# Indexer logits in a two-group encoder step: heads ordered as neighbours, issued in pairs into four PSUM banks

## What was changed

The pieces of a tile that has two parts are ordered part by part, so that neighbours in the list are always two heads of the same part, on the two row halves. Bursts hold an even number of pieces (two or four instead of three or four; the mean of 3.5 per unit stays). The pieces go into four PSUM banks in turn, and only every second piece waits, for the ReLU of the pieces two to four places before the pair to be done. ScalarE reads from the same four banks; its own buffers and the GpSimd adds stay as they are. The table of VectorE's items takes 0.85 instead of 1.7 ns of TensorE time per column of a piece: with it, 259 of the 586 items are placed behind projection units instead of 299, and 327 instead of 287 behind attention steps.

```diff
@@ -68,8 +68,8 @@
-    for _h in range(8):
-        for _i, (_c, _w) in enumerate(_parts):
+    for _i, (_c, _w) in enumerate(_parts):
+        for _h in range(8):
             PIECES.append((_t, _h, _c, _w, _h == 7 and _i == len(_parts) - 1))
@@ -111,7 +111,7 @@
 def pieces_by(u):
-    return min(len(PIECES), max(0, (u - FIRST_PIECE_UNIT + 1) * 7 // 2))
+    return min(len(PIECES), max(0, (u - FIRST_PIECE_UNIT + 1) * 7 // 4 * 2))
@@ -218,7 +218,7 @@
         made = [PIECES[i][3] for i in range(pieces_by(u - 1), pieces_by(u))]
-        pe_time = 10 * width + sum(1.7 * w for w in made)
+        pe_time = 10 * width + sum(0.85 * w for w in made)
@@ -868,11 +868,11 @@
-            if i >= 2:
-                pe.wait_ge(piece_relu, i - 1)
+            if i >= 4 and i % 2 == 0:
+                pe.wait_ge(piece_relu, i - 2)
             r = 64 * (h % 2)
             k0 = (1024 if t == 0 else 0) + c
-            pe.matmul(bank(4 + i % 2)[:, 0:w], iqT[r:r + 64, TOPK_TILES.index(t), h // 2, :],
+            pe.matmul(bank(4 + i % 4)[:, 0:w], iqT[r:r + 64, TOPK_TILES.index(t), h // 2, :],
                       ikT[r:r + 64, k0:k0 + w], start=True, stop=True).then_inc(piece_mm, 1)
@@ -1255,7 +1255,7 @@
-                        act.activation(relu_o[:, i % 2, 0:w], bank(4 + i % 2)[:, 0:w], ACT.Relu).then_inc(piece_relu, 1)
+                        act.activation(relu_o[:, i % 2, 0:w], bank(4 + i % 4)[:, 0:w], ACT.Relu).then_inc(piece_relu, 1)
```

## What the kernel has to compute

```python
def dsa_attention(q, iq, iw, k, v, ik, q_pos, k_pos, topk):
    rel = jax.nn.relu(jnp.einsum('btnd,bsd->btns', iq.astype(jnp.float32), ik.astype(jnp.float32)))
    score = jnp.einsum('btns,btn->bts', rel, iw.astype(jnp.float32))
    admissible = (k_pos[None, :] // CHUNK) <= (q_pos[:, None] // CHUNK)
    score = jnp.where(admissible[None], score, -jnp.inf)
    sel_score, sel = lax.top_k(score, topk)
    ...
```

## Baseline

| | |
|---|---|
| median of 3 runs | 2938.79 us (2937.99 to 2939.99) |
| the profiled execution | 2941.39 us, span 2939.5 us |
| TensorE matmul | 2728.8 us busy, 93% of the span |
| VectorE | 1316.4 us busy, 45% |
| ScalarE | 932.4 us busy, 32% |
| GpSimd | 826.9 us busy, 28% |

### Its profile

How to read it: one execution, slowest core, us unless ns; L and a number is a source line. 1 busy time by engine, 2 the same in 40 slices (tenths; PEclk the granted TensorE clock), 3 DMA queues, 4 the chain that set the end, 5 groups by cost and what they waited for, 6 DMA issues and landing times. The chain is left out here.

```text
span 2939.5 us, 44414 instructions
## 1 busy us (share of the span) xinstructions
PE 2728.8 (93%) x16695; PEld 2469.9 (84%) x16695; DVE 1316.4 (45%) x2840; ACT 932.4 (32%) x2105; POOL 826.9 (28%) x886
## 2 busy tenths in 40 slices
PE   4899997788899999999999989799999999999998
PEld 3666684566699899999999978578989999999998
DVE  6438998888433122222222265684412222222223
ACT  3345505566722211111111151595221111111110
POOL 7577721000022322222222067312222222222220
PEclk8999997899999999999999999999999999999999
DMA  4211132011211211111111013201011111111111
GB/s 135 71 37 58 56 127 93 28 39 33 76 44 30 65 50 44 43 43 43 44 45 50 14 59 102 72 28 44 29 44 44 44 43 44 43 44 44 44 44 61
DMA packets 90945, 154.56 MB, mean 53 GB/s; under 512 B 12240, under 2 KB 27472, under 8 KB 90640
## 3 DMA queue, kind: packets, MB, share of 16 engines
q1 hardware_dynamic: 72832, 128.74, 14.1%
q10 hardware_dynamic: 17936, 23.35, 2.3%
HBM read 127.13 MB, written 24.92 MB: 52 GB/s over the span
## 5 line engine op out<-in xcount | busy, mean ns | idle before, releaser
L813 PE MATMUL s_banks<-act_hi,ring_hi 128*128 128x352 f32 (+1 forms) x2496 | 825.1, 331 | 25.8 <-POOL ring_lo L1550 16.3
L815 PE MATMUL s_banks<-act_hi,ring_lo 128*128 128x352 f32 (+1 forms) x2496 | 818.4, 328 | 0.0
L814 PE MATMUL s_banks<-act_lo,ring_hi 128*128 128x352 f32 (+1 forms) x2496 | 818.0, 328 | 0.0
L1550 POOL TENSOR_TENSOR ring_lo<-raw,ring_hi 128x512 fp32r<-128x512 f32 x264 | 334.9, 1301 | 1232.8 <-ACT ring_hi L1380 1231.3
L813 PEld LDWEIGHTS s_banks<-act_hi,ring_hi 128*128 128x128 f32 x2496 | 471.5, 189 | 29.0 <-POOL ring_lo L1550 16.0
L814 PEld LDWEIGHTS s_banks<-act_lo,ring_hi 128*128 128x128 f32 x2496 | 473.4, 190 | 8.2 <-issue 7.6
L815 PEld LDWEIGHTS s_banks<-act_hi,ring_lo 128*128 128x128 f32 x2496 | 471.6, 189 | 0.0
L1950 DVE TENSOR_TENSOR silu_out<-silu_out,s_banks 128x384 f32<-128x384 f32 x132 | 70.2, 532 | 866.5 <-ACT silu_out L1394 866.4
L1961 DVE TENSOR_TENSOR xT<-xT,bank 128x352 f32<-128x352 f32 (+1 forms) x480 | 253.2, 531 | 191.9 <-PE bank L815 191.9
L1394 ACT ACTIVATE silu_out<-s_banks 128x384 f32<-128x384 f32 x132 | 62.5, 474 | 800.8 <-PE s_banks L815 800.7
L815 PE MATMUL bank<-hT_hi,ring_lo 128*128 128x352 f32 (+1 forms) x960 | 313.6, 327 | 0.0
(11 more groups left out here) (162 smaller groups left out, 3836.9 us busy)
## 6 DMA issues: line engine op xcount, KB each, us to landing
raw<-in_w_up SPq DMA_DIRECT2D x176, 256.0 KB, 3.0
raw<-in_w_down SPq DMA_DIRECT2D x88, 256.0 KB, 3.3
raw<-in_w_even SPq DMA_DIRECT2D x40, 256.0 KB, 2.7
raw<-in_w_out SPq DMA_DIRECT2D x32, 256.0 KB, 3.0
scratch_cq<-p_out ACTq DMA_DIRECT2D x18, 256.0 KB, 2.0
q_tok<-scratch_cq SPq DMA_DIRECT2D x9, 512.0 KB, 3.4
xT<-in_xT SPq DMA_DIRECT2D x8, 544.0 KB, 5.2
out_yT<-xT SPq DMA_DIRECT2D x8, 544.0 KB, 2.7
```

Of the source, the lines that this page charges most:

```text
L813: pe.matmul(out, w_hi, x_hi, start=first, stop=False)
L814: pe.matmul(out, w_hi, x_lo, start=False, stop=False)
L815: return pe.matmul(out, w_lo, x_hi, start=False, stop=last)
L1550: pool.tensor_tensor(ring_lo[:, sl + k, :], raw[:, k % 4, :], ring_hi[:, sl + k, :].bitcast(F32), ALU.subtract).then_inc(lo_done, 1)
```

## Expected

While pieces run, TensorE was taken to bound the kernel, its idle time nearly all for ScalarE's ReLU. 33 us less there and 12 us more in the attention made 21 us faster: 2918 us, range 2902 to 2931.

## Timing with the edit

Faster: a run takes 0.77% less time than it did.

The changed kernel takes 2914.83 us (median of 6 runs, 2906.48 to 2919.63), the kernel before 2938.39 us: a ratio of 0.9923, 95% interval 0.9905 to 0.9942, so about 23 us less. The profiled executions are 2910.7 us long after and 2939.5 us before.

The account below looks back on a forecast made before the run.

Parts of the forecast that it names:

- The gain while pieces run: From 116 to 365 us: 43 us less at the most, 10 us taken off, so 33 us gained.
- 48 pairs at 43 us: Pieces' stretch: all pairs at the first pair's price, scaled by width, about 43 us against 86 us of pieces and idle.
- four pieces' 4.17 us: Bursts at 512 columns: 4.17 us where neighbours are one head, against 1.13 us for two heads on two halves.
- The 10 us taken off for GpSimd: Pieces 448 or 512 wide: GpSimd's adds and the buffers behind them hold ScalarE and the second pair, losing 10 us.
- The 12 us that the attention was to pay for 40 moved items: Attention: VectorE's items moved from the projection are roughly 20 us; half to two thirds, some 12 us, reach the end time.
- The sum: Whole kernel: 33 us less while pieces run, 12 us more in the attention, 21 us faster, 2918 us.
- The rival: Pieces gain only some 15 us, attention pays all 20 us, about 2944 us; no own chance (within 0.2% 0.10, slower 0.05).

## Afterwards

### Why the forecast of 2918 us was near, and which of its steps was wrong

**The main cause.** The kernel became faster by 0.8% because TensorE no longer waits inside a burst of pieces for ScalarE to read the piece two before; a pair now waits for the pieces four and three places ahead of its first one, which belong to an earlier burst. With four PSUM banks instead of two as the only edit, the old kernel took 2920.5 us (ratio 0.9942, 0.9915 to 0.997), and the last piece started 27 us earlier, of the 33 us that the whole change brings there. The new order with two banks and the old wait took 2943.4 us (ratio 1.0018, 0.9994 to 1.0042): no gain. Two things come of an unbroken burst. The waits in it go, and pieces on the two row halves run side by side. With all pieces on one half, and the banks and the wait as changed, the last piece still started 20 us earlier than before the change (6 us of that are the projection's own matmuls, at a mean granted clock of 1.00 against 0.97); the row halves brought the other 13 us.

**The gain while pieces run, forecast at 33 us: measured 33.2, but the step behind it was misread.** The forecast priced 48 pairs at 43 us in all, and the pieces now keep TensorE busy for 43.1 us. That the sum met the 33.2 us so closely is partly luck: pieces and the idle time before them fell by 30.1 us (86.2 to 56.1), and the other 3 us lie in the projection's own matmuls up to the last piece (160 to 157 us busy), which the change does not touch.

The forecast took four pieces' 4.17 us to be long because neighbours in the list were two parts of one head. That was wrong. With four banks and the old order, the same four pieces took 1.99 us, as long as in the new order, and the kernel took 2918.6 us (ratio 0.9923, as after the whole change). With two banks and the new order, the four took 4.17 us as before. The kernel before had already such a burst: here the first two pieces are of two heads, on two halves (1.13 us together), and the end still comes 4.17 us after the start.

```profile
341.25 1.13 PE L875 MATMUL bank<-ikT,iqT 64*128 64x512 f32 x4
343.06 2.36 PE L875 MATMUL bank<-ikT,iqT 64*128 64x512 f32 x4 [0.68 <-ACT relu_o L1258]
```

What made them long was the wait inside the burst. The weight loads of the old kernel show it in the burst of one head's neighbours (timeline, start and length, idle time before and what ended it):

```profile
322.91 0.29 PEld L875 LDWEIGHTS bank<-ikT,iqT 64*128 64x128 f32 x2 [0.35 <-issue]
...
324.72 0.29 PEld L875 LDWEIGHTS bank<-ikT,iqT 64*128 64x128 f32 x2 [0.66 <-ACT relu_o L1258]
...
325.96 0.29 PEld L875 LDWEIGHTS bank<-ikT,iqT 64*128 64x128 f32 x2 [0.94 <-ACT relu_o L1258]
```

The weight load of the third piece waits for the first ReLU, that of the fourth for the second. When the third, which is on the other half, is let go at 324.72, the first two are all but done (they take 1.98 us from 322.91), so nothing is left to run beside it. TensorE's matmul rows show this burst as 4.17 us of unbroken work, and the 14.0 us of idle time in them leave such waits out. While pieces ran, their weight loads waited 38.0 us for ScalarE, of which the matmul rows show 12.4 as idle time; after the change it was 17.2 us, of which they show 13.0.

**The 10 us taken off for GpSimd: right in kind and nearly in size, not in place.** The forecast had the pieces without any idle time before them, and then 10 us back for GpSimd's adds, where pieces are 448 or 512 wide. Measured: 13.0 us idle before pieces, in seven waits. Five at 448 and 512 columns make 5.0 us; the two longest, 8.0 us together, come at 320 and 384, in these rows of the changed kernel's timeline:

```profile
187.74 0.81 PE L875 MATMUL bank<-ikT,iqT 64*128 64x320 f32 x4
193.33 1.44 PE L875 MATMUL bank<-ikT,iqT 64*128 64x320 f32 x4 [4.78 <-ACT relu_o L1258]
...
226.66 1.65 PE L875 MATMUL bank<-ikT,iqT 64*128 64x384 f32 x4 [3.17 <-ACT relu_o L1258]
```

ScalarE's rows ahead of them had waited for GpSimd:

```profile
192.39 0.56 ACT L1264 ACTIVATE score<-relu_o,idx_w 128x320 f32<-128x320 f32 x1 [4.90 <-POOL score L1516]
...
225.73 0.56 ACT L1264 ACTIVATE relu_w<-relu_o,idx_w 128x320 f32<-128x320 f32 x1 [4.95 <-POOL score L1516]
```

GpSimd was late with its add (L1516) because other work of its own stood ahead of it, as before the first of the two:

```profile
186.85 2.03 POOL L1495 TENSOR_TENSOR head_rstd<-head_rstd,neg_half 128x8 f32<-128x8 f32 x1
...
189.81 1.27 POOL L571 TENSOR_TENSOR ring_lo<-raw,ring_hi 128x512 fp32r<-128x512 f32 x1
191.03 2.68 POOL L1516 TENSOR_TENSOR score<-score,relu_w 128x512 f32<-128x512 f32 x2
```

So the chain is GpSimd's add, ScalarE's second buffer, the ReLU, the second pair. Both waits were followed by a slow stretch: the granted clock was 0.50 (1.2 GHz) from 191.9 to 198.7 us and from 226.1 to 232.9 us, TensorE having been idle since 188.6 and 223.5, and the pair at 193.33 took 1.44 us where the pair of the same width ahead of the wait had taken 0.81. The four banks take out the short wait on the ReLU; the ring of two buffers behind ScalarE and GpSimd's order of work set the long ones that remain. The better the bursts, the more of it shows: 0.4 us idle with one row half, 5.6 with both halves in the old order, 13.0 in the new.

**The 12 us that the attention was to pay for 40 moved items: the mis-sized term.** The attention took 354.1 us before and 353.6 after, but TensorE's part of it ran at a mean granted clock of 0.91 before (291.3 us busy) and of 0.92 after (285.1 us). Over all traces of this study the attention took 349.6, 351.9 and 354.1 us with 287 items behind its steps (mean 351.9), and 353.6, 353.6, 355.0, 355.1 and 359.7 us with 327 (mean 355.4). The 3.5 us between the means are less than either group's own spread, and the clock is part of that spread. At a mean of 0.92 stand the 351.9 us of the old kernel with four banks alone and 287 items,

```profile
430.30:782.20 351.90, 287.12 (x2508) 203.21 (x2506) 280.23 (x725) 224.97 (x527) 12.05 (x19) 0.92 0.14 46
```

against 353.6 to 355.1 us with 327 items in four traces; at 0.91, the 354.1 us of the old kernel against 359.7 us. So 40 items cost the attention some 2 to 6 us, by an estimate from these few traces, and not 12. The size of the work was right (20 us forecast, VectorE 17 us busier). The error was to read "VectorE 229 of 265 us busy, TensorE 217" as a stage that pays for half of what is added. The waits say more than the shares: VectorE itself stood 45.6 us waiting for TensorE's products in this stage before the change, and 30.1 us after it. With only the item table changed, the old kernel took 2939.8 us (ratio 1.001, 0.9989 to 1.0031); with only the table put back, the changed kernel took 2921.3 us, not the 2903 us that 12 us in the attention would have made of it, and its last piece started 10.5 us later.

**The sum.** The trace of the changed kernel is 31.6 us ahead when the output projection starts, where the forecast had 21. The medians lie 23.6 us apart (17 to 28 us by the interval): behind the attention the traces lose 2.8 us, and the profiled pair, 28.8 us apart, is 5.2 us further apart than the medians, while the old kernel's own runs spread from 2924.7 to 2955.1 us. So the forecast of 21 us came out this near partly by luck: its term for the attention was 6 to 10 us too large, and most of that does not show in the medians.

**The rival, that GpSimd's adds bound the shorter bursts and the attention pays in full, ending at 2944 us,** held in neither half: the pieces' stretch became 33.2 us shorter and not 15, with 13.0 us of idle time left in it, and the attention paid some 2 to 6 us and not 20.

**The two row halves.** Four pieces of 512 columns take 1.99 us on two halves and 3.70 us on one. The Trainium skill, "TensorEngine Tiling (Array Packing)", section "Key Properties", says that different tiles of the array can load weights and multiply in parallel; the traces agree with these two numbers.

### What to carry to other kernels

Before a list is reordered so that small matmuls pair up, see whether the engine may run them together at all: a wait between them, on a buffer of the same burst, undoes any order, and its place is in the rows of the weight loads, not in those of the matmuls. Give a burst as many PSUM banks as it has pieces and let its wait look back to the burst before. And price work that moves to another stage by the waits of the engine that gets it, not by its share of busy time.

### What the runs showed of the hardware that was not expected

With four banks and the old order, two pieces on one row half, followed by two on the other, took no longer than two on one half alone: 1.99 us for four against 1.98 us for two, and the next unit started 1.92 us after the burst began. With all four on one half it started 3.63 us after. So the second half's pieces did not start only when the first half's last piece did: at 3.70 / 4 = 0.93 us a piece, that order would have taken three slots, 2.8 us. The weight loads show when they started (two records to a piece). First the burst on both halves in the old order, then the one with all pieces on one half:

```profile
313.84 0.31 PEld L875 LDWEIGHTS bank<-ikT,iqT 64*128 64x128 f32 x4 [0.35 <-issue]
314.38 0.20 PEld L875 LDWEIGHTS bank<-ikT,iqT 64*128 64x128 f32 x2 [0.23 <-issue]
314.81 0.20 PEld L875 LDWEIGHTS bank<-ikT,iqT 64*128 64x128 f32 x2 [0.23 <-issue]
```

```profile
322.51 0.29 PEld L875 LDWEIGHTS bank<-ikT,iqT 64*128 64x128 f32 x2 [0.35 <-issue]
323.04 0.19 PEld L875 LDWEIGHTS bank<-ikT,iqT 64*128 64x128 f32 x1 [0.24 <-issue]
...
325.19 0.19 PEld L875 LDWEIGHTS bank<-ikT,iqT 64*128 64x128 f32 x1 [0.24 <-issue]
```

On one half two loads come first and six more one by one. On two halves each of these steps has twice as many, from the first 0.31 us on, although the program lists both pieces of the first half ahead of the second half's. So in this burst the second half's first piece started with the first half's first one, and ahead of its second. The Trainium skill, "TensorE: Matmul & The Clock Gate", section "The mechanism", has matmuls start and end strictly in program order; by that rule the burst would have been the three slots, and the measurement decides against it for this case.
